# Ten slots in one order for the expert slabs, loaded around the output projection

### Which function is being tuned?

```python
for l in range(DEPTH):
    mod = c_act @ w_mod[l] + b_mod[l]
    sh1, sc1, gt1, sh2, sc2, gt2 = jnp.split(mod[:, None, :], 6, axis=-1)
    h = rms_norm_2(x, norm1_g[l]) * (1.0 + sc1) + sh1
    (rq, rk, rv, rg, dq, dk_, dv_, gq, gk, gv, ga, gr) = split_cols(h @ w_in[l], IN_SPLITS)
    ...
    x = x + gt1 * (mixed @ w_out[l])
    h2 = (rms_norm_2(x, norm2_g[l]) * (1.0 + sc2) + sh2).reshape(B_ * S_, D)
    idx, gates = route(h2, router_w, router_b)      # 32 experts in 8 groups, two of one group
    y = moe(h2, idx, gates, w_gate[l], w_up[l], w_down[l])   # (silu(x wg) * (x wu)) wd, gated
    x = x + gt2 * y
```

### What does the change do?

All slabs now stand in one order with one slot each. The expert slabs use ten slots: the six of the ring, one in space that was scratch for GpSimd's DMA descriptors (SPARE), one over the tables that the mixer reads (TABLE), and the two arena places (NEAR, FAR). Each takes the slab that follows the one it held longest ago, all through the expert stage; only the ring's slots are loaded by halves. Around the output projection slab 2 is issued ahead of w_out, then 0, 1, 4 and 6, then 5 and 3 when the mixer's tables are read, then 7 when the mixer has ended. The tables are loaded again for the second layer. The branch and the rows picked for the next layer move from ahead of the last group to ahead of the fifth of eight. The modulation weights go into SyncE's queue, between the MLP slabs, and GpSimd's queue carries nothing.

```diff
-EXTRA = {6: 0, 7: 1}
-LAYER = MOE + HOME_SLABS - len(EXTRA) - WIN
+SPARE, TABLE, NEAR, FAR = range(SLOTS, SLOTS + 4)
+POOL = SLOTS + 4
+BESIDE = {2: SPARE, 3: FAR, 5: TABLE, 7: NEAR}
+LAYER = MOE + HOME_SLABS - WIN
 HALVED = tuple(range(2 * GROUP_SLABS)) + tuple(range(HOME_SLABS - 6, HOME_SLABS))
+MIDDLE = NG // 2
...
+def slab_slots():
+    slot, before, count, last = [], [], [], {s: s - SLOTS for s in range(SLOTS)}
+    for n in range(WIN + DEPTH * LAYER):
+        m = (n - WIN) % LAYER - (MOE - WIN) if n >= MOE else -1
+        if m in BESIDE:
+            s = BESIDE[m]
+        else:
+            free = [s for s in last if s < SLOTS or m >= POOL and (s != TABLE or m < HOME_SLABS - POOL)]
+            s = min(free, key=lambda s: last[s])
+        slot.append(s)
+        before.append(last.get(s, -1))
+        count.append(slot.count(s))
+        last[s] = n
+    return slot, before, count
+
+SLOT, BEFORE, COUNT = slab_slots()
+HALVED_SLABS = {n for n in (lay * LAYER + MOE + m for lay in range(DEPTH) for m in HALVED) if SLOT[n] < SLOTS}
...
     @block.sync
...
+        def load_mod(l, s):
+            if s >= 2:
+                sp.wait_ge(mod_used, MODS * l + s - 1)
+            sp.dma_start(mod_slots[s % 2].rearrange("p (k n) -> p k n", k=KD),
+                         cols_of(w_mod[l], 512 * s)).then_inc(mod_landed[s % 2], 16)
...
             for j in range(6):
                 load_cols(n + 3 + 2 * j, w1, 512 * (j + 2))
                 load_rows(n + 4 + 2 * j, w2, 512 * (j + 1))
+                if j == 0:
+                    sp.wait_ge(h_ready, 8 * l + 8)
+                for s in (2 * j, 2 * j + 1):
+                    load_mod(l, s)
...
+                load_rest(2)
                 for s in range(2):
                     load_cols(at + WOUT + s, w_out[lay], 512 * s)
...
-                for m in (0, 2):
-                    load_two(m)
-                ring.wait_done(sp, at + WOUT + 1)
-                for m in range(4, HOME_SLABS - GROUP_SLABS, 2):
-                    load_two(m)
+                load_slabs((0, 1))
+                load_slabs((4, 6))
+                sp.wait_ge(r_decayed, lay * 4 + 4)
+                load_rest(5)
+                load_rest(3)
+                sp.wait_ge(mix_ready, lay * 3 + 3)
+                load_rest(7)
+                load_slabs((8, 9))
+                for m in range(POOL, MIDDLE * GROUP_SLABS, 2):
+                    load_slabs((m, m + 1))
...
-                for m in range(HOME_SLABS - GROUP_SLABS, HOME_SLABS, 2):
-                    load_two(m)
+                for m in range(MIDDLE * GROUP_SLABS, HOME_SLABS, 2):
+                    load_slabs((m, m + 1))
+                if lay + 1 < DEPTH:
+                    home.wait_done(sp, max(m for m in range(HOME_SLABS) if SLOT[at + MOE + m] == TABLE))
+                    sp.dma_start(const_t, const_t_d).then_inc(const2_in, 16)
...
-                for g in range(1, NG - 1):
+                for g in range(1, MIDDLE):
                     group(home, g * GROUP_SLABS, g, g * SB)
                 pe.wait_ge(t_table, lay + 1)
                 pe.sem_inc(held, 1)
                 with pe.If(more_blocks(pe) > 0):
...
                 if lay + 1 < DEPTH:
                     permute(lay + 1, 5)
                     pe.wait_ge(t_picked, lay + 2)
-                group(home, (NG - 1) * GROUP_SLABS, BLOCKS - 1, (NG - 1) * SB)
+                for g in range(MIDDLE, NG):
+                    group(home, g * GROUP_SLABS, OVER + g, g * SB)
...
-    nc = bacc.Bacc("TRN2", target_bir_lowering=False, num_devices=1)
+    nc = bacc.Bacc("TRN2", target_bir_lowering=False, num_devices=1, dynamic_dma_scratch_size=64)
```

More of the change, by code:

```diff
@@ L102 @@
 LEVELS = 8
-CONST_2 = {"rot64": 128, "tri": 128, "before": 128, "level_mask": (LEVELS - 1) * P, "inv_r": 1, "inv_d": 8,
-           "decay": 4 * NT * S, "mask_d": NT * S, "slotj": 2 * SB, "iota32": 32, "iota8": 8,
+CONST_2 = {"before": 128, "inv_r": 1, "inv_d": 8, "slotj": 2 * SB, "iota32": 32, "iota8": 8,
            "iotab": OVER, "slot0": 1, "by16": KD}
+CONST_T = {"rot64": 128, "tri": 128, "level_mask": (LEVELS - 1) * P, "decay": 4 * NT * S, "mask_d": NT * S,
+           "gain_q": DH, "gain_k": DH, "wa2": 128, "ba": 128}
 assert SB * 2 == P
 PARAM_1 = {"norm1": 2 * KD, "norm2": 2 * KD, "conv": 3 * KD}
-PARAM_2 = {"bmod": 48, "norm1": KD, "norm2": KD, "gain_r": 1, "gain_q": DH, "gain_k": DH, "gain_d": 1,
-           "gain_g": 1, "one_minus_lam": 1, "neg_lam": 1, "lam": 4 * DH, "wa2": 128, "ba": 128}
+PARAM_2 = {"bmod": 48, "norm1": KD, "norm2": KD, "gain_r": 1, "gain_d": 1,
+           "gain_g": 1, "one_minus_lam": 1, "neg_lam": 1, "lam": 4 * DH}
 PARAM_R = {"router": KD * E, "router_b": E}
@@ L131 @@
 MAGIC = 1.5 * 2.0 ** 23
-def place(lay, m):
-    return lay * LAYER + MOE + m - sum(x < m for x in EXTRA)
-HALVED_PLACES = {place(lay, m) for lay in range(DEPTH) for m in HALVED if m not in EXTRA}
+def slab_slots():
[12 more added lines that the diff above has]
+    return slot, before, count
@@ L142, in is_halved @@
+SLOT, BEFORE, COUNT = slab_slots()
+HALVED_SLABS = {n for n in (lay * LAYER + MOE + m for lay in range(DEPTH) for m in HALVED) if SLOT[n] < SLOTS}
 def is_halved(n):
-    return n in HALVED_PLACES
+    return n in HALVED_SLABS
 def halved_until(n):
-    return sum(is_halved(m) for m in range(n + 1))
+    return sum(m <= n for m in HALVED_SLABS)
 def halved_in_slot(n):
-    return sum(is_halved(m) for m in range(n % SLOTS, n + 1, SLOTS))
+    return sum(m <= n and SLOT[m] == SLOT[n] for m in HALVED_SLABS)
@@ L157, with __init__, tile, wait_landed @@
 class Ring:
-    def __init__(self, slots, landed, done, credit=0, half_landed=None, half_done=None):
-        self.slots, self.landed, self.done, self.credit = slots, landed, done, credit
+    def __init__(self, slots, landed, done):
+        self.slots, self.landed, self.done = slots, landed, done
+    def tile(self, n):
+        return self.slots[:, n % SLOTS, :]
+    def wait_landed(self, eng, n):
+        eng.wait_ge(self.landed[n % SLOTS], (n // SLOTS + 1) * 16)
+    def wait_done(self, eng, n):
+        eng.wait_ge(self.done, n + 1)
@@ L162, in __init__ @@
+class Slabs:
+    def __init__(self, tiles, landed, done, half_landed, half_done):
+        self.tiles, self.landed, self.done = tiles, landed, done
         self.half_landed, self.half_done = half_landed, half_done
     def tile(self, n):
-        return self.slots[:, n % SLOTS, :]
+        return self.tiles[SLOT[n]]
     def wait_landed(self, eng, n, turns=0):
-        eng.wait_ge(self.landed[n % SLOTS], (turns + (n // SLOTS + 1)) * 16)
+        eng.wait_ge(self.landed[SLOT[n]], (turns + COUNT[n]) * 16)
@@ L170, in wait_half_landed, with wait_done @@
     def wait_half_landed(self, eng, n):
[L171 to L175, removed]
-        else:
-            self.wait_done(eng, n)
-    def wait_done(self, eng, n, turns=0):
-        eng.wait_ge(self.done, turns * SLOTS + (n + 1 + self.credit))
+        eng.wait_ge(self.half_landed[SLOT[n]], halved_in_slot(n) * 16)
+    def wait_done(self, eng, n, turns=0):
+        eng.wait_ge(self.done, turns * SLOTS + n + 1)
@@ L183, with wait_free, wait_half_free, __init__ @@
+    def wait_free(self, eng, n):
+        if BEFORE[n] >= 0:
+            self.wait_done(eng, BEFORE[n])
+    def wait_half_free(self, eng, n):
+        if is_halved(BEFORE[n]):
+            eng.wait_ge(self.half_done, halved_until(BEFORE[n]))
+        else:
+            self.wait_free(eng, n)
 class Home:
-    def __init__(self, lay, ring, tiles, landed, done):
-        self.lay, self.ring, self.tiles, self.landed, self.extra_done = lay, ring, tiles, landed, done
+    def __init__(self, lay, slabs):
+        self.at, self.slabs = lay * LAYER + MOE, slabs
@@ L189, in tile @@
     def tile(self, m):
-        return self.tiles[EXTRA[m]] if m in EXTRA else self.ring.tile(place(self.lay, m))
+        return self.slabs.tile(self.at + m)
     def halved(self, m):
-        return m in HALVED and m not in EXTRA
+        return is_halved(self.at + m)
     def wait_landed(self, eng, m):
[L196 to L199, removed]
+        self.slabs.wait_landed(eng, self.at + m)
@@ L201, in wait_half_landed @@
     def wait_half_landed(self, eng, m):
-        self.ring.wait_half_landed(eng, place(self.lay, m))
+        self.slabs.wait_half_landed(eng, self.at + m)
     def wait_done(self, eng, m):
[L205 to L208, removed]
+        self.slabs.wait_done(eng, self.at + m)
     def done(self, m):
-        return self.extra_done if m in EXTRA else self.ring.done
+        return self.slabs.done
@@ L213, in half_done @@
     def half_done(self, m):
-        return self.ring.half_done
+        return self.slabs.half_done
 class Over:
@@ L265, in loop, with program @@
         return end
-def program(nc, x_d, xp_d, common_d, const_a_d, const_2_d, param_1_d, param_2_d, param_r_d, pos_d,
+def program(nc, x_d, xp_d, common_d, const_a_d, const_2_d, const_t_d, param_1_d, param_2_d, param_r_d, pos_d,
```

(133 more changed lines are left out.)

### Where does the old version spend its time?

One profiled execution on the slowest core, in us unless ns is written; L12 is line 12 of the kernel. 1 busy time (PEld: TensorE's weight loads), 2 busy tenths in 40 slices (PEclk: granted clock), 3 DMA queues, 4 the chain that ended last, 5 costly groups with the idle time before them and its releaser, 6 DMA issues.

```text
span 2212.5 us, 23363 instructions
## 1 busy us (share of the span) xinstructions
PE 2077.4 (94%) x9698; PEld 1290.8 (58%) x9698; DVE 807.3 (36%) x1717; ACT 291.2 (13%) x576; POOL 21.5 (1%) x28
## 2 busy tenths in 40 slices
PE   8999999999999999999999888879999999888888
PEld 5666668888888888767743333333657643333333
DVE  3444533455331455445442222221355432222122
ACT  1222321000100000123210000000224110000000
POOL 0000000000000000000000000000000000000000
PEclk9999999999999999999999999999999999999999
DMA  7333345787445587432489999999832689999997
GB/s 316 114 117 140 134 152 220 279 303 272 152 152 216 204 308 285 148 125 84 173 350 422 428 427 429 427 429 420 301 140 89 266 353 427 427 428 428 427 427 328
DMA packets 108596, 623.45 MB, mean 282 GB/s; under 512 B 6096, under 2 KB 8528, under 8 KB 73424
## 3 DMA queue, kind: packets, MB, share of 16 engines
q1 hardware_dynamic: 94816, 566.63, 63.9%
q0 software_dynamic: 12672, 50.33, 6.2%
q10 hardware_dynamic: 1008, 5.07, 0.6%
HBM read 620.96 MB, written 1.05 MB: 281 GB/s over the span
## 4 chain that ended last, share of the span: by engine, by line
PE 74%; DMA 22%; DVE 2%; ACT 1%; issue 1%; SPq 0%; DVEq 0%
PE ps L1948 15%; PE ps L2505 14%; PE ps L2023 11%; DMA ring<-in_w_up 11%; DMA ring<-in_w_gate 10%; PE ps L1985 10%; PE ps L2189 5%; PE ps L2537 3%; PE ps L2182 3%; PE ps L2339 2%; PE ps L2076 1%; PE ps L2517 1%; PE ps L2046 1%; PE ps L2066 1%; PE ps L2056 1%
## 5 line engine op out<-in xcount | busy, mean ns | idle before, releaser
L2505 PE MATMUL ps<-ring,hT 128*64 128x512 f32 x992 | 254.0, 658 | 93.1 <-DMA ring<-in_w_gate 52.6
L1948 PE MATMUL ps<-hT,ring 128*128 128x256 f32 x1408 | 309.8, 381 | 3.6 <-ACT tmp L757 2.4
L1948 PEld LDWEIGHTS ps<-hT,ring 128*128 128x128 f32 x1408 | 268.0, 191 | 41.8 <-issue 3.1
L2023 PE MATMUL ps<-ring,hT 128*128 128x384 f32 x768 | 257.9, 490 | 2.2 <-DMA ring<-in_a_wqkv 2.2
L2537 PE MATMUL ps<-ring,arena 128*64 128x512 f32 x1024 | 226.9, 595 | 10.7 <-ACT arena L1053 9.6
L2505 PEld LDWEIGHTS ps<-ring,hT 128*64 128x64 f32 x992 | 82.9, 150 | 255.7 <-issue 254.5
L2505 PE MATMUL ps<-ring,tmp 128*64 128x512 f32 x992 | 224.5, 592 | 1.3 <-DMA ring<-in_w_up 1.3
L1985 PE MATMUL ps<-arena,ring 128*128 128x256 f32 x1024 | 224.7, 379 | 0.0
L1985 PEld LDWEIGHTS ps<-arena,ring 128*128 128x128 f32 x1024 | 193.6, 189 | 28.0
L2023 PEld LDWEIGHTS ps<-ring,hT 128*128 128x128 f32 x768 | 143.1, 191 | 94.2 <-DMA ring<-in_a_wqkv 2.9
L1765 DVE TENSOR_SCALAR arena<-arena 128x512 f32<-128x512 f32 x32 | 13.7, 427 | 427.3 <-ACT arena L1049 427.3
(11 more groups left out here) (355 smaller groups left out, 1681.1 us busy)
## 6 DMA issues: line engine op xcount, KB each, us to landing
ring<-in_w_gate SPq DMA_DIRECT2D x44, 2048.0 KB, 18.1
ring<-in_w_up SPq DMA_DIRECT2D x44, 2048.0 KB, 19.1
ring<-in_w_down SPq DMA_DIRECT2D x44, 2048.0 KB, 19.1
ring<-in_mlp_w SPq DMA_DIRECT2D x32, 2048.0 KB, 9.0
arena<-in_w_mod POOLq DMA_DIRECT2D x24, 2048.0 KB, 9.9
ring<-in_w_up SPq DMA_DIRECT2D x40, 1024.0 KB, 9.5
ring<-in_w_down SPq DMA_DIRECT2D x40, 1024.0 KB, 10.4
ring<-in_a_wqkv SPq DMA_DIRECT2D x24, 1536.0 KB, 6.5
```

The lines of the kernel that those rows point to most:

```text
L1948: e = te.matmul(out[:, j, :], w[:, k, c0 + 128 * j:c0 + 128 * j + 128], src[:, k, :], start=(k == order[0]), stop=(k == order[-1]))
L2023: e = te.matmul(bank(r)[:, 0:WIDTH_A], h3[:, k, r * P:(r + 1) * P], weights[:, k, :], start=(k == HEAD_ORDER[0]), stop=(k == HEAD_ORDER[-1]))
L2505: e = te.matmul(bank(b)[SB * h:SB * h + SB], xs(k)[:, col:col + SB], slabs.tile(m + h).rearrange("p (k n) -> p k n", k=KD)[:, k, :], start ...
```

### What were the times without the change?

| what | value |
|---|---|
| time, median of three runs | 2213.7 us (2213.14 to 2215.66) |
| time of the profiled execution | 2214.28 us |
| its span | 2212.5 us |
| TensorE matmul busy | 2077.4 us, 94% of the span |
| VectorE, ScalarE, GpSimd busy | 807.3, 291.2, 21.5 us |
| DMA traffic | 623.45 MB, mean 282 GB/s |
| chain that ended last | TensorE 74%, DMA 22%, VectorE 2% |
| TensorE waiting for gate slabs, up slabs | 52.6 us, 41.0 us |

### Faster or slower?

The edit saved 1.0% of the run time.

The changed kernel takes 2191.39 us (median of four runs, 2187.40 to 2194.30) against 2213.59 us before: a ratio of 0.9895, 95% interval 0.988 to 0.9909, 22.2 us less. The prediction was 2181 us, 2170 to 2196.

What follows compares the result with a forecast made beforehand. The prediction took transfers to set the pace in both expert stages, with the DMA engines full at 428 GB/s. It summed 32 + 4 - 4 = 32 us, taking 2213.7 to about 2181 us, range 2170 to 2196.

Steps and rivals of the forecast that it cites:

- 16 us per layer: Both expert stages: net gain from slabs loaded early and ten slots, 16 us per layer, 32 in both.
- four slabs loaded early, 19.6 us: Behind the output projection: eight slabs in place or on their way instead of four, 4 x 4.9 = 19.6 us less per layer.
- about 10 us of idle time near 1101 to 1111 us: After the tenth slab, the queue idles about 10 us until the first half of expert slabs is read, giving back gain.
- some 7 us that six slots lost before: Following stretch of the expert stage: about 7 us lost before through having six slots only, mostly saved by ten.
- 2 us per layer for the tail: End of each expert stage: last up slabs sit in slots not loaded by halves, costing 2 us per layer.
- The 4 us for the branch in mid-stage: First expert stage: branch and picked rows held TensorE ahead of the last group; idle time hides them mid-stage, 4 us gained.
- What was said to change nothing: Modulation weights moved to SyncE's queue: no change expected, as TensorE bounds that part.
- The tables' second load: Tables loaded again behind the first layer's last slab, 4.9 us, where the queue has room.

### Why was the prediction right, and 10 us too low?

**Main cause.** The expert stages are bound by transfers: from about 240 us after the first issue of w_out, the weights of the output projection, they run at 427 GB/s up to the layer's last up slab, before and after alike. The change has eight slabs in place or on their way, in place of four, when the projection gives the ring back, and ten slots in place of six keep the queue from stopping for long behind them. The layer's last up slab lands 570.1 us after the first issue of w_out, where it was 586.4 (read in the second layer): 16.3 us per layer. The early loads need the slots. With the same early loads but only six slots after them the kernel took 2213.6 us, no faster than before (ratio 0.9996, 0.9987 to 1.0006), and the slab landed after 586.6 us. With ten slots but the loads as late as before the change it took 2204.1 us, and the slab landed after 577.3 and 576.1. So the slots alone bring 9 to 10 us per layer, the early loads on top 6 to 7, and the early loads without them nothing.

**The 16 us per layer was right, and so were its parts; what was missed is that one hangs on the other.** The prediction counted four slabs loaded early, 19.6 us, less what the queue gives back: about 10 us of idle time near 1101 to 1111 us, against some 7 us that six slots lost before and ten mostly save. The first layer's bytes bear it out, in the 127 us after the first issue of w_out and the 110 us behind them, before and then after (window, length, busy PE, PEld, DVE, ACT, POOL, PEclk, DMA share, GB/s):

```profile
961.56:1088.56 127.00, 125.21 (x630) 84.38 (x631) 66.72 (x158) 39.32 (x77) 0.00 (x0) 1.00 0.29 103
1088.56:1198.56 110.00, 107.79 (x574) 51.80 (x574) 46.87 (x130) 16.11 (x40) 0.00 (x0) 1.00 0.91 372
```

```profile
962.96:1089.96 127.00, 125.21 (x630) 84.48 (x631) 66.58 (x158) 39.30 (x77) 0.00 (x0) 1.00 0.40 152
1089.96:1199.96 110.00, 107.79 (x574) 53.79 (x574) 46.82 (x130) 16.10 (x40) 0.00 (x0) 1.00 0.88 357
```

In the first stretch 6.2 MB more are moved, and one slab, 2.1 MB, is issued ahead of it: 8.3 MB, or 19.5 us at 427 GB/s. In the second 1.65 MB less are moved, 3.9 us. That gives 15.6 us, where 16.3 were measured. But the prediction priced six slots at the 7 us that they lost before, so with early loads and six slots some 10 of the 19.6 us should have been left. In the run with the six slots the second stretch moved 294 GB/s in place of 357, which is 16 us of transfers, and nothing was left. A slab loaded early is kept as a gain only if the transfers do not stop for a slot later on.

**The step that failed: 2 us per layer for the tail.** The prediction put that price on the last up slabs, which stand in slots that are not loaded by halves. It measured 5.5 us in the first layer and 6.3 in the second (19.2 and 20.0 us from the landing to the last down product, in place of 13.7). Loading the last six slabs by halves in any slot brought the tail back to 13.7 us and the time to 2181.5 us, 9.9 us less. The tails are 7.8 of the 10.4 us between the forecast and the measured time (11.8 in place of 4). There are two parts. As a whole slab must land before any of the pair's work begins, 32 matmuls are left in place of 16, 7.1 us in place of 3.65, or 3.4 us. The rest, 2.2 and 2.9 us, is TensorE's clock. TensorE had waited 5.8 us for the slab, and the granted clock stood at 0.50, the lower of its two levels, 1.2 GHz, while the first 14 of the 32 matmuls ran in the second layer. That layer of the changed kernel (a stretch of 1 us just behind the landing and one 6 us later, columns as above; then the first matmul and one of the later ones, with start, duration and, in brackets, the idle time before and what ended it):

```profile
2164.00:2165.00 1.00, 1.00 (x6) 0.42 (x4) 0.00 (x0) 0.00 (x0) 0.00 (x0) 0.50 0.99 410
2170.00:2171.00 1.00, 1.00 (x8) 0.42 (x6) 0.00 (x0) 0.00 (x0) 0.00 (x0) 1.00 0.49 205
```

```profile
2163.08 1.08 PE L2550 MATMUL ps<-spare,hT 128*64 128x512 f32 x1 [5.78 <-DMA arena<-in_w_up]
2169.51 0.59 PE L2550 MATMUL ps<-spare,tmp 128*64 128x512 f32 x1
```

The Trainium skill, page "TensorE: Matmul & The Clock Gate", section "HAM oscillation — how this bites in real kernels", describes this: waits for data between bursts of matmuls let the clock fall, and the next burst starts slow. The trace agrees, with 10.05 us against the 7.10 us that the same 32 matmuls take at a granted clock of 1.00.

**The 4 us for the branch in mid-stage are not there.** The prediction expected them from moving the branch and the picked rows away from the last group. With both put back there the kernel took 2188.3 us, no more than the changed kernel, and the first layer's slab landed at the same 570 us. TensorE's stall at that place, 3.8 and 4.5 us, was covered by its wait for the last up slab:

```profile
2161.34 0.61 PE L2550 MATMUL ps<-spare,hT 128*64 128x512 f32 x1 [1.67 <-DMA arena<-in_w_up]
```

It waited 1.25 and 1.67 us there in place of 5.8, the granted clock stayed at 1.00, and the 32 matmuls took 7.10 us in both layers. The run with the loads late has the branch in mid-stage as well, and there TensorE waited 6.2 and 5.8 us and took 9.05 and 8.68. So the clock's part of the tail goes with the branch's new place: the move, counted as 4 us gained, lost 2.2 and 2.9 us in the tails. For the kernel before an estimate remains: if its first layer's slab landed 586.4 us after the first issue of w_out at 961.56, as in the second layer, the down product could have ended at 1561.7 us, and it ended at 1563.4. The branch held it by some 2 us at most.

**What was said to change nothing.** The modulation weights in SyncE's queue cost nothing: TensorE's busy time in the six stretches of 100 us from 300 to 900 us is the same before and after to 0.01 us (98.80 and 100.00 us in the last two). The Trainium skill, page "DMA: Bandwidth & Descriptors", section "Issuing engines are not separate DMA queues", says that transfers share the same 16 DMA engines whichever engine issues them. No run here puts that to the test; the traces show only that the move between the queues left TensorE's stretches as they were. The tables' second load cost nothing either: from the last down product of the first layer to the first issue of w_out it is 40.6 us, in both traces (1563.4 to 1604.0, 1552.2 to 1592.8).

**The sum by the measured terms.** 16.3 twice for the landing, 2 for the branch, less 5.5 and 6.3 for the tails and 1.4 by which the changed kernel's profiled execution reached the first w_out later (962.96 against 961.56): 21.4 us, where the two spans differ by 21.7. The 1.4 us are hardly the change's: four variants with the same work ahead of it reached w_out at 961.4 to 963.6. So the forecast lay 10.4 us too low by 7.8 for the tails, some 2 for the branch and 1.4 for this, with 0.6 the other way for the landing.

**What stays open.** The wait of 5.8 us and the low clock behind it are read from profiled executions: in four stages with the branch in mid-stage and whole slabs at the end, against two with the branch late. The times of the two kernels, 2191.4 and 2188.3 us, fit, but their intervals overlap. The changed kernel's four runs spread over 6.9 us, those with the branch late over 1.2; why is not known.

### What carries over to other kernels?

When a stream of weights sets the pace, count slots before early loads: data in place ahead of the stage is a gain only as far as the transfers then never stop for a slot, and the two have to be tried apart to know which pays. Whatever lands last should be usable in parts: here the two up slabs at the very end, loaded whole, cost 11.8 us over both layers, over a third of what slots and early loads brought. A stall of an engine that waits for data anyway can be free: here the branch cost nothing near the end, where it filled a wait, and moving it away only made that wait longer. Which landing ends the stage tells where a stall counts.

### What did the runs show of the hardware?

The stream of 2 MB slabs from HBM held 425 to 428 GB/s on this core in the long full stretches, with some four slabs queued (18 us from issue to landing before, 4.9 us a slab) or some eight (36 to 41 us after): a deeper queue moved no more bytes per second, it only kept the engines from running dry.

A late slab can cost twice: TensorE, idle for 5.8 us before it, ran the first matmuls behind it at a granted clock of 0.50, 1.06 us each in place of 0.59, and the 32 took 9.29 and 10.05 us in place of 7.10. After waits of 1.25 and 1.67 us for the same slab, with the branch late, the clock stayed at 1.00 and the 32 took 7.10. With the slabs by halves the same pair was half done when the last half landed, and the 16 matmuls left took 3.66 us at a granted clock of 1.00.
